# The convolution's states through a packed buffer in a decoder step

## What was changed

The states are loaded with one DMA into a packed tile `conv_st`, whose layout is that of the array in memory. VectorE copies it into the windows of `ue` once the new tokens are in, then copies the last 30 columns of the prompt into `convp_st` and the last 30 of each window back into `conv_st`. The two stores read these tiles. They stay at their place in GpSimd's order.

```diff
+        conv_st = sb("conv_st", [P, CT, NB, CW - 1], scope=ex)
+        convp_st = sb("convp_st", [P, CT, CW - 1], scope=ex)
...
-            for ct in range(CT):
-                pool.dma_start(ue[:, ct, PW:].rearrange("p (b w) -> p b w", b=NB)[:, :, 0:CW - 1],
-                               a["conv_state"][:, ct]).then_inc(conv_prev_loaded, 16)
+            pool.dma_start(conv_st[:], a["conv_state"]).then_inc(conv_prev_loaded, 16)
...
             pool.wait_ge(bank_free, taken(PROJ_T + 2 * CT - 1))
-            pool.dma_start(o["convp"], ue[:, :, NP:PW]).then_inc(conv_stored, 16)
-            for ct in range(CT):
-                pool.dma_start(o["convs"][:, ct], ue[:, ct, PW:].rearrange("p (b w) -> p b w", b=NB)[:, :, NS:SWD]
-                               ).then_inc(conv_stored, 16)
+            pool.wait_ge(conv_packed, 1)
+            pool.dma_start(o["convp"], convp_st[:]).then_inc(conv_stored, 16)
+            pool.dma_start(o["convs"], conv_st[:]).then_inc(conv_stored, 16)
...
-            dve.wait_ge(conv_prev_loaded, 16 * CT)
+            dve.wait_ge(conv_prev_loaded, 16)
+            windows = [[PW + NB * SWD, CT], [SWD, NB], [1, CW - 1]]
+            move(strided(ue[:, :, :], PW, windows), conv_st[:])
+            dve.drain()
+            move(convp_st[:], ue[:, :, NP:PW])
+            move(conv_st[:], strided(ue[:, :, :], PW + NS, windows)).then_inc(conv_packed, 1)
```

More of the change, by code:

```diff
@@ L308, in build @@
         dve_set = sem("dve_set")
+        conv_packed = sem("conv_packed")
         state_copied, conv_prev_loaded = sem("state_copied"), sem("conv_prev_loaded")
@@ L498, in _ @@
                              y_st[:, r * 4 + 2:r * 4 + 4, :]).then_inc(y_second_stored, 16)
-            for s, n in ((y_first_stored, 2), (y_second_stored, 2), (y_sample_stored, 1), (conv_stored, 1 + CT), (mem_stored, 2), (kp_stored, G), (vp_stored, 1),
+            for s, n in ((y_first_stored, 2), (y_second_stored, 2), (y_sample_stored, 1), (conv_stored, 2), (mem_stored, 2), (kp_stored, G), (vp_stored, 1),
                          (state_copied, 2 * NB * (2 + 4)), (tails_copied, 2 * G)):
@@ L552, in _ @@
             pool.wait_ge(mem_stored, 16 * 2)
-            pool.wait_ge(conv_stored, 16 * (1 + CT))
+            pool.wait_ge(conv_stored, 16 * 2)
             pool.wait_ge(normed, 4 + 2 * G)
@@ L686, in gate @@
                 act.dma_start(dst, gate_st[:, t % 2, :]).then_inc(gates_stored[t % 2], 16)
-            act.wait_ge(conv_stored, 16 * (1 + CT))
+            act.wait_ge(conv_stored, 16 * 2)
             act.wait_ge(ln_centered, 1)
@@ L1022, in gate @@
                 split_lo(n + 5)
-            dve.wait_ge(conv_stored, 16 * (1 + CT))
+            dve.wait_ge(conv_stored, 16 * 2)
             dve.memset(to_row[:], 0.0)
```

## What the kernel has to compute

```
def conv_branch(h_glu, prev, conv_w, conv_b, ln_g, ln_b, w_o):
    a, b = jnp.split(h_glu, 2, axis=-1)
    u = a * jax.nn.sigmoid(b)
    u_ext = jnp.concatenate([prev, u], axis=1)
    c = lax.conv_general_dilated(u_ext, conv_w[:, None, :].astype(u_ext.dtype), window_strides=(1,),
                                 padding='VALID', dimension_numbers=('NWC', 'WIO', 'NWC'),
                                 feature_group_count=C_CONV) + conv_b
    c = jax.nn.silu(layernorm(c, ln_g, ln_b))
    return c @ w_o, u_ext[:, -(CONV_W - 1):]
```

## Where the time went without the edit

| What | Value |
|---|---|
| median of three runs | 3199.36 us |
| the profiled execution: own time, span | 3196.39 us, 3194.8 us |
| busy over the span: TensorE, VectorE, ScalarE, GpSimd | 94%, 63%, 43%, 8% |
| loads of the states (line 511) | 8 DMAs of 120 KB, issued 4.3 to 10.5 us, landing in 13.2 to 16.1 us |
| stores of the samples' states (line 546) | 8 DMAs of 120 KB, issued 508.6 to 514.7 us, landing in 12.8 to 29.9 us |
| DMA packets under 512 bytes, whole kernel | 24768 of 227188 |
| taps on VectorE (lines 1014 and 1015) | from 296 to 616 us |
| chain that ended last, 514 to 544 us | the load `raw<-in_w_proj`, from 514.32 us for 29.37 us |
| chain that ended last, 1.0 to 36 us | load of `m_raw` to 9.4 us, then its norm on ScalarE, TensorE and VectorE |

### Profiler output for the unedited kernel

How to read it: one execution, slowest core, us unless ns; L and a number is a source line. 1 busy time by engine, 2 the same in 40 slices (tenths; PEclk the granted TensorE clock), 3 DMA queues, 4 the chain that set the end, 5 groups by cost and what they waited for, 6 DMA issues and landing times.

```text
span 3194.8 us, 54045 instructions
## 1 busy us (share of the span) xinstructions
PE 3009.3 (94%) x21026; PEld 2777.8 (87%) x21026; DVE 2007.6 (63%) x2971; ACT 1361.9 (43%) x1825; POOL 252.0 (8%) x294
## 2 busy tenths in 40 slices
PE   5999998998868999999899999999999999999999
PEld 4899998866767998999899999999999887787777
DVE  4445886654323334643579986777774777787776
ACT  3343332344233333333334445777773443444444
POOL 1000001001000000100011101111100011011110
PEclk8999999989889999999999999999999999999999
DMA  4467778335654996867587878888887889999895
GB/s 163 164 224 279 275 266 207 116 114 182 232 208 159 392 369 255 310 241 260 193 296 272 280 280 289 309 331 307 328 315 265 310 331 334 335 339 331 329 329 186
DMA packets 227188, 854.95 MB, mean 268 GB/s; under 512 B 24768, under 2 KB 47312, under 8 KB 205104
## 3 DMA queue, kind: packets, MB, share of 16 engines
q1 hardware_dynamic: 182336, 563.68, 50.5%
q0 software_dynamic: 27088, 246.09, 21.6%
q10 hardware_dynamic: 17568, 42.48, 3.5%
HBM read 800.44 MB, written 139.26 MB: 294 GB/s over the span
## 4 chain that ended last, share of the span: by engine, by line
PE 75%; DMA 11%; DVE 8%; ACT 3%; issue 2%; DVEq 1%; SPq 0%; ACTq 0%; POOL 0%
PE ps L1546 19%; PE ps L1547 19%; PE ps L1548 19%; DMA raw<-in_v_rows 8%; PE ps L2028 3%; PE ps L2030 3%; PE ps L2029 3%; DVE w_lo L929 3%; PE ps L1993 2%; ACT w_hi L627 2%; DMA kv<-in_k_units 2%; DMA raw<-in_w_proj 1%; PE ps L1646 1%; PE ps L1718 1%; PE ps L1581 1%
## 5 line engine op out<-in xcount | busy, mean ns | idle before, releaser
L929 DVE TENSOR_TENSOR w_lo<-raw,w_hi 128x1024 fp32r<-128x1024 f32 x864 | 1057.4, 1225 | 950.7 <-ACT w_hi L627 944.3
L627 ACT ACTIVATE w_hi<-raw 128x1024 fp32r<-128x1024 f32 x864 | 912.2, 1058 | 1455.4 <-PE ps L1548 1077.8
L1546 PE MATMUL ps<-xs_hi,w_hi 128*128 128x320 f32 (+1 forms) x4672 | 1409.9, 302 | 46.2 <-ACT hb L669 12.4
L1547 PE MATMUL ps<-xs_lo,w_hi 128*128 128x320 f32 (+1 forms) x4672 | 1393.8, 298 | 0.0
L1548 PE MATMUL ps<-xs_hi,w_lo 128*128 128x320 f32 (+1 forms) x4672 | 1393.0, 298 | 0.0
L1546 PEld LDWEIGHTS ps<-xs_hi,w_hi 128*128 128x128 f32 x4672 | 893.0, 191 | 65.6 <-issue 44.2
L1547 PEld LDWEIGHTS ps<-xs_lo,w_hi 128*128 128x128 f32 x4672 | 893.3, 191 | 1.1
L1548 PEld LDWEIGHTS ps<-xs_hi,w_lo 128*128 128x128 f32 x4672 | 892.5, 191 | 0.0
L2028 PE MATMUL ps<-w_hi,cf_hi 128*128 128x512 f32 x1024 | 402.9, 393 | 15.8 <-DVE cf_lo L1499 15.8
L2030 PE MATMUL ps<-w_hi,cf_lo 128*128 128x512 f32 x1024 | 403.5, 394 | 0.0
L2029 PE MATMUL ps<-w_lo,cf_hi 128*128 128x512 f32 x1024 | 403.0, 394 | 0.0
(11 more groups left out here) (295 smaller groups left out, 1888.1 us busy)
## 6 DMA issues: line engine op xcount, KB each, us to landing
raw<-in_w_u SPq DMA_DIRECT2D x256, 512.0 KB, 4.6
raw<-in_v_rows SPq DMA_DIRECT2D x256, 512.0 KB, 6.9
raw<-in_w_gate_oproj SPq DMA_DIRECT2D x136, 512.0 KB, 5.9
raw<-in_w_proj SPq DMA_DIRECT2D x120, 512.0 KB, 4.9
o_sw_k<-in_sw_k POOLq DMA_DIRECT2D x32, 1020.0 KB, 7.5
o_sw_v<-in_sw_v POOLq DMA_DIRECT2D x32, 1020.0 KB, 7.3
kv<-in_k_units SPq DMA_DIRECT2D x104, 256.0 KB, 7.1
kv<-in_v_units SPq DMA_DIRECT2D x104, 256.0 KB, 7.1
```

The lines of the kernel that those rows point to most:

```text
L627: A(w_hi[:, s, :], raw[:, s, :], ACT.Copy).then_inc(hi_done, 1)
L929: TT(w_lo[:, s, :], raw[:, s, :], w_hi[:, s, :].bitcast(F32), ALU.subtract).then_inc(lo_done, 1)
L1546: pe.matmul(out, a_hi, b_hi, start=start, stop=False)
L1547: pe.matmul(out, a_hi, b_lo, start=False, stop=False)
```

## On the chip

Change in run time: -0.52%.

The changed kernel takes 3181.76 us, the median of five runs (3180.95 to 3183.39), against 3197.21 us for the kernel before over five runs. The ratio is 0.9948 with a 95% interval of 0.9934 to 0.9963, so the change makes the kernel faster by about half a per cent. The profiled execution took 3183.39 us, the slowest of the five, with a span of 3181.7 us.

What follows compares the result with a forecast made beforehand. TensorE was taken to bound the kernel where the change acts. From 3199.4 us the stall's 15.3 us came off, with nothing for moves or dense load, giving 3184.1 us; predicted 3184 us, 8 times in 10 between 3180 and 3189 us.

Steps and rivals of the forecast that it cites:

- The stall and its size: Behind the convolution-state store, 530 to 560 us: TensorE loses 15.3 us, 12.4 us idle, the rest at lowered clock; should vanish.
- What made the stall: At the convolution-state stores: 120-byte pieces land in 21.1 us, and TensorE waits for a weight load that takes 29.37 us.
- The dense store's landing: At the convolution-state store: about 960 KB, dense, should land in some 7 us, like the 1020 KB copies' 6.7 us.
- the lead that TensorE had: After 514 us TensorE still worked off about 18 us; a weight load beside the dense store should land well within that.
- The moves: Three VectorE moves behind the last write of ue, estimated 4.9 us, fit into 6.48 us of idling and cost nothing.
- The start: At the kernel's start the first norm is a chain of compute, so the dense load should give nothing measurable.

## Afterwards

### Why the prediction was right

The main cause of the measured gain is that the burst of stores in 120-byte pieces, eight issued within 7 us, no longer starves TensorE of weights. A piece is the 30 float32 values of one window. With the stores alone put back to such pieces, the kernel took 3200.68 us, 1.0001 of the kernel before measured beside it; with the stores alone dense and the old loads, it took 3179.78 us, 0.9938.

**The stall and its size.** The prediction took 15.3 us as lost behind the stores, 12.4 us of idle TensorE and the rest at a lowered clock, and expected all of it back. In the changed kernel TensorE is busy for all 45 us between 515 and 560 us at full clock, and the stretch from the convolution's first weight block to the layer norm's sums fell from 325.6 to 310.5 us, by 15.1 us. The medians moved by 15.4 us (3197.21 less 3181.76). This step held. That the two agree so closely is in part luck: the interval of the ratio leaves 12 to 21 us. The stall isn't the same in every execution either; with the old stores put back the same stretch took 328.7 us. The forecast of 3184 us came out 2.2 us too high, almost all of it because it was counted from 3199.4 us, the median of three runs, where five give 3197.21 us.

**What made the stall.** The prediction blamed the 120-byte pieces alone. Two other readings were open. The number of DMAs falls too, but eight dense loads and eight dense stores of the same 120 KB each, with pieces of 960 bytes, kept the whole gain (0.9941). The second reading was that small pieces cost TensorE their time wherever they lie. The kernel before with its eight stores spread over 50 us, pieces and all, ran at 0.9947, and TensorE waited for nothing between 500 and 600 us. So the cause has two halves, small pieces and all at once, and the prediction named only the first.

The trace's DMA records show it from below. In the burst of the kernel before, the store packets of 4200 and 3480 bytes (35 and 29 pieces) took 1.00 and 0.81 us in the mean. At 144 of each over 16 engines, the prompt's store included, they add up to 16.3 us for every DMA engine. Dense packets of 7680 bytes took 0.29 us; with the prompt's store all dense packets add up to 2.6 us for every engine. A weight load issued into the burst took 29.37 us, against a median of 3.6 us over the weight loads from 490 to 620 us.

The Trainium skill's page "DMA: Bandwidth & Descriptors" (Specifications) asks for transfers of at least 512 B for line rate and names a read-modify-write below that. The trace agrees with the direction: eight stores in 120-byte pieces landed in 21.1 us in the median, in 960-byte pieces in 6.6 us. No run here shows the mechanism, nor where between the two the change lies.

**The dense store's landing, mis-sized.** It was expected to land in some 7 us, as the copies of 1020 KB do, and took 11.5 us. The copies issued ahead of it on the same queue were still moving: their last packet ended at 512.7 us, and the store, issued at 505.9 us, moved its first at 511.5 us. Nothing hung on it, since weight loads beside it came within the lead that TensorE had.

**The moves, mis-sized but off the path.** The estimate was 4.9 us, from a 1024-element operation of 1.22 us; they took 2.59 us. That operation subtracts one tile from another. The moves read a single tile, and 1920 elements took 1.15 us. The Trainium skill's page "VectorE: DVE Perf Modes" (What auto-detection actually checks) has single-source work from SBUF to SBUF run in a doubled mode (2×_2P) where the outermost dimensions of source and destination are both even or equal. The trace agrees, at about half the time per element; both have 8 channel tiles outermost here. That they cost nothing held: behind the moves VectorE still idled 5.29 us, until ScalarE had the next weight block's high part ready.

**The start.** The prediction gave the dense load nothing measurable, and that held, though one pair of profiles seems to say otherwise: VectorE's last write into `ue` began at 284.5 us before and 280.7 us after. It doesn't follow the load. With the dense load and the old stores it began at 286.0 us, with the old loads and dense stores at 280.2 us, with eight dense DMAs each way at 280.6 us, and with old loads and spread stores at 284.2 us. What sets the two groups apart is TensorE's granted clock between 100 and 120 us, first before and then after:

```profile
core 0: us, PE busy (x) PEld busy (x) DVE busy (x) ACT busy (x) POOL busy (x), PEclk, DMA share, GB/s
100.00:110.00 10.00, 7.18 (x47) 6.55 (x46) 4.34 (x5) 2.39 (x3) 0.00 (x0) 0.86 0.61 204
110.00:120.00 10.00, 10.00 (x37) 8.03 (x36) 2.45 (x2) 2.98 (x3) 0.00 (x0) 0.80 0.16 59
```

```profile
100.00:110.00 10.00, 7.18 (x49) 6.53 (x49) 4.15 (x5) 2.11 (x2) 0.00 (x0) 1.00 0.63 200
110.00:120.00 10.00, 10.00 (x46) 8.29 (x45) 4.13 (x4) 4.24 (x4) 0.00 (x0) 1.00 0.42 128
```

In the three late profiles the clock fell there for a while to the lower of its two levels, 1.2 GHz and not 2.4 (0.93 and 0.73 with the dense load and the old stores, 0.84 and 0.82 with the spread stores); in the three early ones it stayed at 1.00. TensorE had been equally busy in the two profiles shown. At 0.86 and 0.80 that is 3.4 us of 20 lost, most of the 3.8 us between before and after. The three early ones are the kernels with dense stores, but all stores are issued after 500 us and can't act at 100 us. With one profile of each kernel, why the clock fell in those three stays open.

**What the profiled spans hide.** The two spans differ by 13.1 us and not by 15. Ahead of the convolution's first weight block the changed kernel's profile is 2.5 us shorter (288.7 against 291.2 us), and behind the convolution it is 4.5 us longer (2582.5 against 2578.0 us), which reads like a gain given back. Four variants that change only these loads and stores took 2573.6 to 2587.3 us for that last part, and old and dense stores overlap there. So it is read here as the spread between executions, and the medians are the measure.

### What to carry to other kernels

A store that no engine waits for can still stop TensorE, when its pieces are short and it keeps the DMA engines full for longer than the weight buffers last. Look for a stretch in which the DMA share is full while the GB/s fall, and compare the landing time of the loads in it with the buffers' lead, the time for which TensorE can still work on blocks that have landed. Two cures worked equally well here, 0.9948 and 0.9947: longer pieces, packed by an engine in time that it has to spare, or the same pieces issued one DMA at a time.

### What the runs showed of the hardware beyond that

In the burst, stores of 120-byte pieces were slower than one at a time. Packets of 4200 bytes took 1.00 us in the mean with eight stores issued within 7 us, and 0.31 us with the stores some 7 us apart. All packets of these stores add up to 16.3 us for every DMA engine in the one case and to 5.2 us in the other, for the same bytes and pieces. So the length of the pieces is the smaller part of the loss, 5.2 us against the dense stores' 2.6 us, and the crowding the larger. The weight loads' packets of 4096 bytes slowed too: between 515 and 530 us they took 0.62 us in the mean in the kernel before and 0.19 us in the changed one. Whether the stores hinder each other or the weight loads between them do was not tried.

The stall also costs clock. Between 545 and 560 us of the kernel before, right behind 12.4 us of idling, TensorE was busy for 14.71 us but did only 83 matmuls, at a granted clock of 0.81. Up to 551 us they followed each other every 0.27 us, at the lower clock level (1.2 GHz), and then every 0.15 us, at 2.4 GHz. The changed kernel did 104 there at full clock.
